# Attention of a hybrid decoder trunk: three blocks in flight, division on GpSimd, transposes in half-block turns, and VectorE's and TensorE's side work reordered

**Profile.** How to read it: one execution, slowest core, us unless ns; L and a number is a source line. 1 busy time by engine, 2 the same in 40 slices (tenths; PEclk the granted TensorE clock), 3 DMA queues, 4 the chain that set the end, 5 groups by cost and what they waited for, 6 DMA issues and landing times.

```text
span 2922.2 us, 40619 instructions
## 1 busy us (share of the span) xinstructions
PE 2722.3 (93%) x16567; PEld 2593.6 (89%) x16567; DVE 1488.2 (51%) x1642; ACT 582.4 (20%) x888; POOL 1020.5 (35%) x406
## 2 busy tenths in 40 slices
PE   8887779989999999998999999986999999999997
PEld 6876559889999999997999999975989999999996
DVE  3964653634333443365666666666272444234437
ACT  4001641400000000023344333333140000000002
POOL 2432016186666666530000000010524444444442
PEclk9987579999999999999999999988999999999998
DMA  4323003253233333313121221210201111111111
GB/s 144 91 63 85 1 7 118 89 209 109 108 110 120 112 111 113 139 58 117 67 73 60 74 74 59 73 52 32 101 22 44 43 44 44 49 43 43 43 47 70
DMA packets 88992, 223.81 MB, mean 77 GB/s; under 512 B 22887, under 2 KB 38280, under 8 KB 88728
## 3 DMA queue, kind: packets, MB, share of 16 engines
q1 hardware_dynamic: 69280, 178.82, 17.9%
q10 hardware_dynamic: 19592, 43.32, 4.0%
HBM read 163.34 MB, written 58.74 MB: 76 GB/s over the span
## 4 chain that ended last, share of the span: by engine, by line
PE 63%; DVE 9%; issue 2%; ACT 2%; DMA 0%; POOL 0%; DVEq 0%; ACTq 0%; SPq 0%; POOLq 0%
PE ps L335 41%; PE ps L1672 7%; PE ps L1733 3%; PE ps L344 3%; DVE lev L1799 2%; DVE h_lo L695 2%; PE ps L415 2%; ACT lev L1926 2%; PE ps L448 1%; PE ps L462 1%; DVE ck L1799 1%; DVE ssq L673 1%; PE ps L1773 1%; DVE cum L1799 1%; DVE raw L1799 1%
## 5 line engine op out<-in xcount | busy, mean ns | idle before, releaser
L257 POOL TENSOR_TENSOR w_hi<-w_raw,ones 128x1024 fp32r<-128x1024 f32 x148 | 364.5, 2463 | 1793.8 <-PE ps L335 826.4
L335 PE MATMUL ps<-a_hi,w_hi 128*128 128x352 f32 x1896 | 617.8, 326 | 29.5 <-DVE u_p L998 11.3
L335 PE MATMUL ps<-a_hi,w_lo 128*128 128x352 f32 x1896 | 616.6, 325 | 0.0
L335 PE MATMUL ps<-a_lo,w_hi 128*128 128x352 f32 x1896 | 613.6, 324 | 0.0
L259 POOL TENSOR_TENSOR w_lo<-w_raw,w_hi 128x1024 fp32r<-128x1024 f32 x148 | 426.3, 2880 | 11.6
L335 PEld LDWEIGHTS ps<-a_hi,w_hi 128*128 128x128 f32 x1896 | 359.3, 189 | 31.8 <-DVE u_p L998 11.6
L335 PEld LDWEIGHTS ps<-a_lo,w_hi 128*128 128x128 f32 x1896 | 362.6, 191 | 0.0
L335 PEld LDWEIGHTS ps<-a_hi,w_lo 128*128 128x128 f32 x1896 | 359.9, 190 | 0.0
L335 PE MATMUL ps<-h_hi,w_hi 128*128 128x352 f32 x1056 | 343.8, 326 | 5.2 <-POOL w_lo L259 5.1
L335 PE MATMUL ps<-h_hi,w_lo 128*128 128x352 f32 x1056 | 341.9, 324 | 0.0
L335 PE MATMUL ps<-h_lo,w_hi 128*128 128x352 f32 x1056 | 340.1, 322 | 0.0
(11 more groups left out here) (289 smaller groups left out, 4439.0 us busy)
## 6 DMA issues: line engine op xcount, KB each, us to landing
w_raw<-w SPq DMA_DIRECT2D x156, 512.0 KB, 3.4
p_raw<-w SPq DMA_DIRECT2D x32, 512.0 KB, 4.5
w_hi_scratch<-p_hi SPq DMA_DIRECT2D x32, 512.0 KB, 2.7
w_lo_scratch<-p_lo SPq DMA_DIRECT2D x32, 512.0 KB, 3.5
w_hi<-w_hi_scratch SPq DMA_DIRECT2D x32, 512.0 KB, 3.9
w_lo<-w_lo_scratch SPq DMA_DIRECT2D x32, 512.0 KB, 4.9
x_scratch<-x ACTq DMA_DIRECT2D x16, 528.0 KB, 2.9
x<-x_scratch ACTq DMA_DIRECT2D x16, 528.0 KB, 7.7
```

The lines of the kernel that those rows point to most:

```text
L257: pool.tensor_tensor(hi, whole, bc(ones[:, 0:P], 1, KC), ALU.mult).then_inc(hi_made, 1)
L335: mm = pe.matmul(tiles[:, t], wt[:, b, w], at_[:, k, cols], start=(n == 0 and i == 0), stop=(n == len(ks) - 1 and i == 2))
```

**Starting point.**

- median of three runs: 2917.92 us (2913.95 to 2923.55)
- the profiled execution's own time, and its span: 2924.52 us, 2922.2 us
- mean granted TensorE clock in it: 0.951
- busy: TensorE, VectorE, ScalarE, GpSimd: 93%, 51%, 20%, 35%
- 300 to 320 us (attention blocks): TensorE busy, granted clock: 17.38 us, 0.50
- 360 to 380 us (attention blocks): TensorE busy, granted clock: 13.32 us, 0.67
- 380 to 400 us (last blocks): TensorE, VectorE, ScalarE busy: 9.47, 9.93, 10.14 us
- 1355 to 1365 us (before the HGRN heads): TensorE busy, clock: 2.87 us, 0.83
- GpSimd multiply of 128x512 (S5 states), mean: 1269 ns
- VectorE multiply of 128x2048 by the reciprocal sums, mean: 2158 ns

**Computes.**

```python
def rms_norm(x, w):
    xf = x.astype(jnp.float32)
    y = xf * lax.rsqrt(jnp.mean(xf * xf, axis=-1, keepdims=True) + RMS_EPS) * w
...
def sink_attention(q, k, v, bias, mask, sinks):
    s = jnp.einsum('bnqkgd,bnskd->bnkgqs', q, k) * (SWA_HEAD_DIM ** -0.5)
    s = jnp.where(mask[None, :, None, None], s + bias[None, None], NEG_INF)
    sink = jnp.broadcast_to(sinks..., s.shape[:-1] + (1,))
    p = jax.nn.softmax(jnp.concatenate([s, sink], axis=-1), axis=-1)[..., :-1]
    return jnp.einsum('bnkgqs,bnskd->bnqkgd', p, v)
...
def trunk(x, ...):
    for layer in range(DEPTH):                      # DEPTH = 2
        h = rms_norm(x, p['norm_mix_pre'][layer])
        if layer % 2 == 0:
            u, q, k, v = jnp.split(h @ p['w_in_even'][idx], split_even, axis=-1)
            a_out, h_re, h_im = s5_mixer(u, ...)    # diagonal complex state space, then a GLU
            b_out, kw, vw = swa_prompt(q, k, v, ...)  # window 128, 8 heads of 64, 2 KV heads
            mix = jnp.concatenate([a_out, b_out], axis=-1) @ p['w_out_even'][idx]
        else:
            q, fz, iv, gz = jnp.split(h @ p['w_in_odd'][idx], split_odd, axis=-1)
            c_out, s_new = hgrn2_mixer(q, fz, iv, gz, lower_bounds[idx], ...)
            mix = c_out @ p['w_out_odd'][idx]
        x = x + rms_norm(mix, p['norm_mix_post'][layer])
        h = rms_norm(x, p['norm_mlp_pre'][layer])
        h = jnp.square(jax.nn.relu(h @ p['w_up'][layer])) @ p['w_down'][layer]
        x = x + rms_norm(h, p['norm_mlp_post'][layer])
```

**Modification.** Prompt attention keeps three blocks in flight (`prob` has three buffers, scores run three blocks ahead), VectorE makes only the reciprocal of the sums and GpSimd multiplies the probabilities by it. A block is transposed and copied in two halves through two PSUM banks; the output matmuls go to banks 6 and 7 in turn, and VectorE alone takes the result, 128 partitions at once. The samples' turns are placed among the first blocks. In the input projection the S5 preparation is cut in ten pieces instead of eight, shared out by a list; TensorE's S5 stage starts without the wait for `prepared`, lag 0 comes ahead of quarter 0, quarter 1 behind lag 1, and quarter 3 ahead of the outputs. In layer 1 the lower bound moves behind the sixth tile of the first head, and its constants are loaded to another address.

```diff
             tt(sm[:, 4], li, li, ALU.mult)
             tt(sm[:, 3], sm[:, 3], sm[:, 4], ALU.add)
             c.after(); c(dve.reciprocal(sm[:, 3], sm[:, 3]))
+            yield
...
@@ -969,7 +970,7 @@
                     c.after(); c(TS(sm[:, 9], sm[:, 9], 2.0, None, ALU.mult))
                     tt(sm[:, 8], sm[:, 10], sm[:, 11], ALU.subtract)
                 n *= 2
-                if n in (32, 64):
+                if n in (8, 32, 64):
                     yield
...
+        PIECES_AFTER = (0, 1, 1, 2, 1, 1, 1, 1, 1, 0)
...
                     dve.tensor_tensor(t3((k_t, v_t)[u - 8][:]), un, t3(rstd[:]), ALU.mult).then_inc(in_evac, 1)
-                next(pieces, None)
+                for _ in range(PIECES_AFTER[u]):
+                    next(pieces, None)
             for _ in pieces:
                 pass
...
         def pe_s5(pe):
-            pe.wait_ge(prepared, 1)
             pe.wait_ge(in_evac, LOOKBACK + 10)
...
+            pe.wait_ge(turned_out_a, 1)
+            lag(0)
             pe.wait_ge(turned_out, 1)
             pe.wait_ge(u_in, 16 * 4)
-            pe.wait_ge(turned_out_a, 1)
             quarter_in(0)
-            lag(0)
-            quarter_in(1)
             pe.wait_ge(lags_out, 1)
             lag(1)
+            quarter_in(1)
             pe.wait_ge(lags_out, 2)
             for r in range(2):
                 mm = state_in(7, r, 0, GP, slice(64, P), slice(0, DB), r * P, DB)
             mm.then_inc(vs_done, 1)
             quarter_in(2)
+            quarter_in(3)
             pe.wait_ge(toep_in, 16 * CH)
             pe.wait_ge(h0_placed, 1)
-            trio_out(0)
-            quarter_in(3)
-            for g in range(1, TRIOS):
+            for g in range(TRIOS):
                 trio_out(g)
...
                     tt(hi, hi, h_tmp[:], ALU.add, h_ready)
+                for n in range(NB):
+                    z, w0 = n % 3, W if n == 0 else 0
+                    pool.wait_ge(den_ready, n + 1)
+                    pool.tensor_tensor(prob[z][:, :, w0:], prob[z][:, :, w0:], bc(den[:, z], 2, 2 * W - w0), ALU.mult
+                                       ).then_inc(prompt_norm, 1)
...
-        prob = at("prob", [P, 2, NH, 2 * W], R1 + 77568)
+        prob = [at(f"prob{z}", [P, NH, 2 * W], o) for z, o in enumerate((R1 + 77568, R1 + 77568 + 8192, A0))]
         prob_t = at("prob_t", [P, NH, 2, W], A0 + 16384)
...
-        top = at("top", [P, 2, NH], st)
-        den = at("den", [P, 2, NH], st + 64)
-        sink_e = at("sink_e", [P, 2, NH], st + 128)
+        top = at("top", [P, 3, NH], st)
+        den = at("den", [P, 3, NH], st + 128)
+        sink_e = at("sink_e", [P, 3, NH], st + 256)
...
             pe.transpose(ps[0:NS, 7, 0:P], v_t[:, SEQ:T], ident[:]).then_inc(vt_done, 1)
-            for kv in range(NKV):
+
+            def sample_turn(kv):
                 pe.wait_ge(norm_done, kv + 1)
                 if kv:
                     pe.wait_ge(vt_read, 2)
+                    pe.wait_ge(pt_read_s, 2)
                 for n in range(NB + 1):
                     w = W if n < NB else NS
-                    out = ps[0:w, 4 * kv + n // 4, (n % 4) * P:(n % 4 + 1) * P] if n < NB else ps[0:w, 6 + kv, 0:P]
+                    out = ps[0:w, 4 + n // 4, (n % 4) * P:(n % 4 + 1) * P] if n < NB else ps[0:w, 6 + kv, 0:P]
                     mm = pe.transpose(out, prob_s[:, kv, n * W:n * W + w], ident[:])
                 mm.then_inc(pt_done, 1)
-            for kv in range(NKV):
+
+            def sample_out(kv):
                 rows = slice(kv * HD, kv * HD + HD)
                 pe.wait_ge(pt_read_s, 2 * (kv + 1))
                 for n in range(NB):
                     pe.matmul(ps[rows, 6 + kv, 0:P], c_v[:, n, rows], prob_st[:, kv, n], start=(n == 0), stop=False)
                 pe.matmul(ps[rows, 6 + kv, 0:P], v_tok[0:NS, NB, rows], prob_st[0:NS, kv, NB], start=False, stop=True
                           ).then_inc(o_done, 1)
-
...
+            def turn_half(n, kv):
+                if kv == 0:
+                    pe.wait_ge(prompt_norm, n + 1)
+                pe.wait_ge(*((pt_read, 2 * n + kv) if n or kv else (pt_read_s, 2 * NKV)))
+                for h in range(kv * G, kv * G + G):
+                    for f in ((1,) if n == 0 else (0, 1)):
+                        mm = pe.transpose(ps[:, 4 + (h % G) // 2, ((h % 2) * 2 + f) * W:((h % 2) * 2 + f + 1) * W],
+                                          prob[n % 3][:, h, f * W:(f + 1) * W], ident[:])
+                mm.then_inc(pt_done, 1)
+
+            def out_half(n, kv):
+                pe.wait_ge(pt_read, 2 * n + kv + 1)
+                if kv == 0:
+                    pe.wait_ge(o_read, NKV + max(n - 1, 0))
+                rows, halves = slice(kv * HD, kv * HD + HD), (1,) if n == 0 else (0, 1)
+                for f in halves:
+                    mm = pe.matmul(ps[rows, 6 + n % 2], v_tok[:, n - 1 + f, rows], prob_t[:, kv * G:kv * G + G, f],
+                                   start=(f == halves[0]), stop=(f == 1))
+                if kv:
+                    mm.then_inc(o_done, 1)
+
+            pe.wait_ge(vt_read, 1)
             scores(0)
+            sample_turn(0)
+            sample_turn(1)
             scores(1)
+            sample_out(0)
+            sample_out(1)
+            scores(2)
             for n in range(NB):
-                if n + 2 < NB:
-                    scores(n + 2)
-                pe.wait_ge(norm_done, NKV + n + 1)
-                pe.wait_ge(o_read, NKV + n)
-                if n:
-                    pe.wait_ge(o_read_a, n)
-                halves = (1,) if n == 0 else (0, 1)
-                for h in range(NH):
-                    for f in halves:
-                        mm = pe.transpose(ps[:, 4 + h // 2, ((h % 2) * 2 + f) * W:((h % 2) * 2 + f + 1) * W],
-                                          prob[:, n % 2, h, f * W:(f + 1) * W], ident[:])
-                mm.then_inc(pt_done, 1)
-                pe.wait_ge(pt_read, 2 * (n + 1))
-                for kv in range(NKV):
-                    rows = slice(kv * HD, kv * HD + HD)
-                    for f in halves:
-                        mm = pe.matmul(ps[rows, 4 + kv], v_tok[:, n - 1 + f, rows], prob_t[:, kv * G:kv * G + G, f],
-                                       start=(f == halves[0]), stop=(f == 1))
-                mm.then_inc(o_done, 1)
+                turn_half(n, 0)
+                if n + 3 < NB:
+                    scores(n + 3)
+                turn_half(n, 1)
+                out_half(n, 0)
+                out_half(n, 1)
...
-            for kv in range(NKV):
-                soften_sample(kv)
-            for kv in range(NKV):
-                norm_sample(kv)
-            for kv in range(NKV):
...
+            def take_sample(kv):
                 dve.wait_ge(o_done, kv + 1)
                 rows = slice(kv * HD, kv * HD + HD)
                 c.after(); c(dve.tensor_copy(q_t[rows, :, SEQ:T], ps[rows, 6 + kv, 0:P].rearrange("p (h t) -> p h t", h=G)), o_read)
 
             def soften(n):
 
-                z = n % 2
+                z = n % 3
                 w0 = W if n == 0 else 0
                 dve.wait_ge(sc_done, NKV + n + 1)
-                if n >= 2:
-                    dve.wait_ge(pt_done, NKV + n - 1)
+                if n >= 3:
+                    dve.wait_ge(pt_done, NKV + 2 * (n - 2))
+            def divide(n):
+
+                z = n % 3
+                dve.wait_ge(exp_done, NKV + n + 1)
+                tt(den[:, z], den[:, z], sink_e[:, z], ALU.add)
+                c.after(); c(dve.reciprocal(den[:, z], den[:, z]), den_ready)
+
             def take(n):
 
                 dve.wait_ge(o_done, NKV + n + 1)
-                rows = slice(0, HD)
-                c.after(); c(dve.tensor_copy(q_t[rows, :, n * W:(n + 1) * W], ps[rows, 4].rearrange("p (h t) -> p h t", h=G)), o_read)
-
+                c.after(); c(dve.tensor_copy(q_t[:, :, n * W:(n + 1) * W], ps[:, 6 + n % 2].rearrange("p (h t) -> p h t", h=G)), o_read)
+
+            for kv in range(NKV):
+                soften_sample(kv)
             soften(0)
+            for kv in range(NKV):
+                norm_sample(kv)
+            soften(1)
+            for kv in range(NKV):
+                take_sample(kv)
+            divide(0)
             for n in range(NB):
-                z, w0 = n % 2, W if n == 0 else 0
-                if n + 1 < NB:
-                    soften(n + 1)
+                if n + 2 < NB:
+                    soften(n + 2)
                 if n:
                     take(n - 1)
                 if n >= 4:
                     vec_glu_half(dve, n - 4)
-                dve.wait_ge(exp_done, NKV + n + 1)
-                tt(den[:, z], den[:, z], sink_e[:, z], ALU.add)
-                c.after(); c(dve.reciprocal(den[:, z], den[:, z]))
-                tt(prob[:, z, :, w0:], prob[:, z, :, w0:], bc(den[:, z], 2, 2 * W - w0), ALU.mult, norm_done)
+                if n + 1 < NB:
+                    divide(n + 1)
```

(101 more changed lines are left out.)

**Forecast.** TensorE was taken to bound the kernel but starve for a while in the changed stages; 11 + 8 + 6 + 13 + 6 + 9 = 53 us off 2917.9 gave 2865 us, 8 times in 10 between 2845 and 2892 us.

**Outcome.** Faster: a run takes 1.2% less time than it did.

| | before | after |
|---|---|---|
| median | 2916.54 us (2913.95 to 2923.55, 4 runs) | 2885.16 us (2878.83 to 2885.74, 4 runs) |
| ratio after to before | | 0.9884, 95% interval 0.9852 to 0.9915 |
| profiled execution: span, mean granted clock | 2922.2 us, 0.951 | 2877.1 us, 0.960 |

The kernel is 31 us faster by the medians. That difference has to be kept in mind where one trace is held against the other.

A forecast was written before the change was run, and what follows sets the result against it.

The forecast's parts named there:

- 11 us of gaps: Attention blocks: half-block turns leave about 0.5 us of TensorE's wait, 1.4 us gained per block, 11 us over eight.
- 8 us of clock: Attention matmuls: a denser TensorE is granted a little more than the low clock of 0.5 to 0.67, 8 us in all.
- The samples' turns: Sample part of attention, waits of 5.5 and 4.2 us: weaving it into the first blocks should hide 6 us.
- The division on GpSimd: Attention: about 5.1 us a block on GpSimd, hidden if the third buffer works; VectorE loses 2.3 us a block.
- The rival by which GpSimd's division lands on the chain of every block: Attention: adds some 7 us a block, replacing 2.3 us; other gains absent, about 2955 us; chance of slower 0.02.
- The input projection: VectorE's preparation delays evacuations, waits 11.3 and 7.1 us; splitting the first piece and moving the rest gives back 13 us.
- The S5 stage: An earlier lag product and a quarter ahead of the Toeplitz wait hide its 5.1 us and a little more: 6 us.
- The lower bound: Start of the HGRN heads: moving it out removes most of an 11.7 us wait; weights must still land, so 9 us.

**Why the sum was too large by 22 us.**

The prediction was 2865 us (2845 to 2892), from a sum of 53 us; 2885 us were measured, 31 us below the kernel before. The direction and the range held, but one term of the sum had the wrong sign (24 us too high in the traces), one came to nothing (6 us for the samples), and the gain of the attention blocks was larger than forecast. That these partly cancel, and the time falls inside the range, is luck.

**The main cause of the gain is attention.** The forecast was 25 us for it: 11 us of gaps, 8 us of clock, 6 us of the samples' waits. The traces show 31.9 us from the sample scores to the last output matmul (140.9 us, now 109.0 us), and with the old attention put back alone the changed kernel took 2917 us, ratio 0.9975 to the kernel before, instead of 0.9884. A block in the middle takes 8.0 us instead of 13.7 us. TensorE's waits in the prompt's blocks fell from 34.6 to 10.3 us, and its granted clock, 0.50 to 0.75 in most of the blocks before, was mostly 1.00, at which the scores of a block take 2.96 us instead of 5.65 us. The forecast had both effects, but counted the clock at 1 us a block: of the 5.7 us that this block lost, 1.9 us were gaps and 3.8 us matmul time. That the closed gaps raised the clock is likely and not shown: before, 10 us with 9.68 us of TensorE's work in them (310 to 320 us) were granted 0.50. The clock alone is not enough either: with the old attention put back, two blocks at or near the full clock took 10.0 and 13.9 us, 3.2 and 5.8 us of them waits. Which of the third buffer, the half-block turns, the order of the work and the changed banks carries the gain, no run separates. One part got slower: the output matmuls of a block take 3.12 us at the full clock, where the old order took 1.94 us (345.06 us in the trace with the old attention); why stays open.

**The samples' turns** were forecast at 6 us and gave nothing. Their two waits hardly changed (5.5 and 4.2 us, now 4.6 and 4.6 us). From the sample scores to the first transposes of a prompt block the changed kernel takes 40.2 us and the kernel before 35.7 us, with the same three blocks of scores in it; with the old attention put back, behind the same low clock, it is 41.2 us.

**ScalarE's exponentials** lose, in the diff, the wait of each for the one before, which the forecast left out; they start 0.50 us apart instead of 0.63 us, 1 us less a block. No run isolates that.

**The division on GpSimd.** The forecast took 5.1 us a block, from the S5 states' operations, and held them hidden. It takes 3.60 us and is hidden: TensorE waits 2.2 us for it in all. With the division alone put back on VectorE the kernel took 2891 us against 2885 us, with overlapping intervals. The rival by which GpSimd's division lands on the chain of every block fell; so did the reverse, that this move is what gains.

**The input projection** was forecast at 13 us and gave 12.1 us: the 11.3 us wait is gone and the 7.1 us one is 2.4 us, but a new wait of 10.4 us stands behind the last evacuation, since preparation pieces still run ahead of it and GpSimd's weight split slows them. In the profiled execution of the kernel with dense matmuls ahead of the outputs the split fell elsewhere: six preparation steps of 128x512 took 0.69 us each, where the changed kernel had two of them at 2.71 us, the last evacuation began at 162.9 us instead of 167.9 us, and the wait was 1.5 us.

**The S5 stage is the step that failed.** The forecast was a gain of 6 us: the fourth quarter of the inputs, moved ahead of the outputs, fills a wait. The stage lost 17.8 us in the traces. In the kernel before, this quarter stood among the outputs, and TensorE's clock went from 0.50 to 1.00 over it; the outputs behind it ran at 1.00. Moved ahead, it left the outputs at 0.50 for 62 us, with TensorE never idle. Put back alone, the changed kernel took 2860 us instead of 2885 us; moved ahead alone, the kernel before took 2939 us instead of 2919 us; and four 128x512 matmuls whose results nobody reads, put among the outputs while the quarter stayed ahead, brought 2860 us as well. A longer wait for the Toeplitz rows is not the cause: it was 8.2 us in the changed kernel and 9.2 us with the quarter put back. The forecast priced the quarter by the wait that it fills and not by what it did to the clock of all that followed, which could be read before: the same two rows of outputs take 0.82 and 1.27 us in front of the quarter and 0.50 and 0.73 us behind it. With the right place for these 3 us the whole change comes to 2860 us, 5 us below the forecast.

**The lower bound** was forecast at 9 us and gave 8.9 us in the traces; the 11.7 us wait for VectorE is gone, and 2.7 us of waiting for the weights stand in its place, as forecast. No run isolates it.

What the input projection and the heads gained (12.1 + 8.9 = 21.0 us) is nearly what the S5 stage lost (17.8 us); that is why the changed kernel without its attention could not be told from the kernel before.

**What to carry to other kernels.**

Before a group of matmuls is moved, look at the duration of its neighbours on either side: where the same matmul is shorter behind it than in front of it, the group does a second job, and moving it can cost more than the wait that it fills. A stage in which TensorE is never idle can still run at half its clock for its whole length; read the granted clock beside the busy time. In a pipeline of short blocks, look at gaps and clock together: here a block lost 1.9 us of gaps and 3.8 us of matmul time, while the old order, at or near the full clock, still took 10.0 and 13.9 us a block.

**What the runs showed of the hardware.**

**TensorE's clock.** The S5 outputs, one 128-row matmul and two 64-row ones in turn without a gap, were seen at both levels. Where they began at 0.50 and nothing else came among them they stayed there for the whole stage (62.5 us in the changed kernel and with the division on VectorE or the old attention). In the kernel before with the quarter ahead, 4.0 us of waiting lay in front of them; they began at 1.00, fell to 0.50 after 1.1 us and stayed there. After 3.1 to 6.1 us of matmuls over all 128 rows in their midst they ran at 1.00 to the end of the stage (three kernels). After 8 us of such matmuls ahead of them and 0.9 us of waiting they began at 1.00 and fell to 0.50 within 3 us. The S5 lag products (64 rows, 16 columns of weights) show the same twice: in two of the profiled executions (the fourth quarter put back, and dense matmuls ahead of the outputs) they lost the clock near their start, behind the same 2.0 us of waiting as in the others, and took 13.8 and 13.0 us without a gap instead of 7.16 us, and the clock was back at 1.00 behind the quarter of S5 inputs that followed (3.6 and 3.7 us over all 128 rows). Why these two executions lost it there stays open. The Trainium skill, page "TensorE: Matmul & The Clock Gate", section "What's actually happening", says that throttling is the default and that activity releases it. The attention blocks go with it: with 10.3 us of waits instead of 34.6 us they were mostly granted 1.00. The S5 outputs do not: 62 us of them without a gap stayed at 0.50, and there the measurement decides.

**GpSimd beside VectorE.** In the changed kernel's input projection the same operation on VectorE takes 0.29 us where it starts just ahead of an instruction of GpSimd's weight split, and 2.37 us where it starts behind it; it then ends 0.15 us after GpSimd's (timeline: start us, us, engine, line, what):

```profile
147.50 0.29 DVE L877 TENSOR_TENSOR turn<-turn,sm 128x128 f32<-128x128 f32 x1
147.54 2.51 POOL L257 TENSOR_TENSOR w_hi<-w_raw,ones 128x1024 fp32r<-128x1024 f32 x1 [6.48 <-PE ps L335]
147.83 2.37 DVE L877 TENSOR_TENSOR rest<-turn,sm 128x128 f32<-128x128 f32 x1
150.13 2.38 POOL L259 TENSOR_TENSOR w_lo<-w_raw,w_hi 128x1024 fp32r<-128x1024 f32 x1
150.23 2.42 DVE L877 TENSOR_TENSOR turn<-turn,rest 128x128 f32<-128x128 f32 x1
```

In attention the additions of a bias to scores in PSUM run beside GpSimd's division at 1.22 us each, as in the kernel before, without it; only one of their inputs is in SBUF. The Trainium skill, page "GPSIMD Engine Reference", section "Specifications", states that the SBUF interfaces are shared with VectorE, with contention for operations in a two-port mode or with two SBUF inputs. Both observations agree with it. This is a part of why the 10.4 us wait behind the last evacuation arose. That it is also why the division did no harm where it was put is argued and not shown.
